# New instruction orders at twelve waits of a two-layer mLSTM and latent-attention encoder step

## What was changed

The same work is done; what moves is its order, and in four places which engine does it.

1. **Beginning.** SP issues the key slab first, then two gate DMAs and not five; POOL copies the gate columns that the other three brought (`gate_places`). ACT makes the key slab's high part between the second and third `row_square`, and takes in row 3 instead of DVE. POOL splits the key slab first. DVE builds the first diagonals ahead of `take_in(2)`, and `normed` of group 0 reads `rstd` from its PSUM bank.
2. **Mixers' slab loads.** The fourth slab of the next pair and the fourth latent slab are issued ahead of SP's wait for the chain (`chain_done`).
3. **Rotary product.** POOL's `kr` product (L620) waits for the third pair's `hn_ready` (DVE L2455). The latent slabs' splits stand behind it on POOL.
4. **Attention set-up.** Blocks of maxima move between the sample's scores; ACT copies the transposed probabilities in two halves (L1885), and `q_head(1)` waits for each by itself.
5. **First head.** `q_rope_part(1)` (DVE L2508) goes ahead of the wait `ss_wide`.
6. **Heads' end.** After the last scores DVE makes `mix_lo` 3 to 6, then `finish(7, 1)`, then `mix_lo` 7; POOL's second out slab waits for seven mixed tiles, not five.
7. **First FFN tile.** In the last group `side_by_side` runs k = 4 to 7 for the first bank set and then for the second.
8. **FFN's end.** Three adds of 1408 columns behind the last half round (L2830) become six of 704 columns inside the last two half rounds, each behind a drain.
9. **Between layers.** ACT, not POOL, makes the gate slab's high part; `post_rstd(y, 1)` moves up past one `new_x_square` and three `sum_square`.

```diff
@@ SP: the loads
-                for dst, src, n in ((0, COL_G, 16), (64, COL_KR, 32)) if l else \
-                        ((0, COL_G, 8), (32, COL_G + 8, 8), (64, COL_KR, 32), (96, COL_KR + 16, 16), (112, COL_KR, 16)):
...
+                def gate_slab():
...
+                    for dst, src, n in ((0, COL_G, 16), (64, COL_KR, 32)):
...
                 for i, _, _ in FIRST_PAIR:
                     pair_slab(0, i)
+                    if l == 0 and i == 1:
+                        gate_slab()
...
-                    for i in range(3):
+                    for i in range(4):
                         pair_slab(p + 1, i)
                     sp.wait_ge(chain_done, l * PAIRS + p + 1)
-                    pair_slab(p + 1, 3)
                     store_states(p)
@@ POOL
+            def gate_split(l):
+                pool.wait_ge(key_hi, 2 * l - 1)
+                hi, lo = slab_parts(0, 0, SLAB)
+                pool.tensor_tensor(lo, RAW[:, 0:SLAB], hi, ALU.subtract).then_inc(slab_ready[0], 1)
...
                 if l == 0:
-                    first_split(0)
                     first_split(1)
                     pool.wait_ge(first_loaded, FIRST)
+                    gate_places(0)
+                    pool.drain().then_inc(gate_placed, 1)
+                    first_split(0)
...
                 pool.wait_ge(u_split, l + 1)
+                pool.wait_ge(hn_ready, (l * PAIRS + PAIRS - 1) * 3)
...
-                pool.wait_ge(mix_ready, l * KT + KT - 3)
+                pool.wait_ge(mix_ready, l * KT + KT - 1)
                 plain_split(l, 1, RAW_OUT[1], 1, 1, SLAB_OUT[1])
@@ PE
+                beside = 4 if z % 2 and n == NG - 1 else k1
+                steps = [(k, s) for k in range(k0, beside) for s in range(2)] + [(k, s) for s in range(2) for k in range(beside, k1)]
...
+                            if k == 0 and halves:
+                                pe.wait_ge(pt_oc_hi, l * 4 + n + 1)
@@ ACT
-            for c in range(3):
+            for c in range(2):
                 row_square(c)
+            slab_hi(1)
+            row_square(2)
             act.wait_ge(first_loaded, FIRST)
             row_rsqrt(0)
             take_rstd(0)
             slab_hi(0)
-            slab_hi(1)
+            take_in(3)
             hi_part(0, 0, 0)
...
-                        act.activation(PTT.rearrange("p (t c) -> p t c", t=8)[:, :, 0:P], by(PS[:, 0:SEQ], 8), ACT.Copy)
+                        act.activation(PTT.rearrange("p (t c) -> p t c", t=8)[:, 0:4, 0:P], by(bank(0, BANK), 4), ACT.Copy).then_inc(pt_oc_hi, 1)
+                        act.activation(PTT.rearrange("p (t c) -> p t c", t=8)[:, 4:8, 0:P], by(bank(1, BANK), 4), ACT.Copy)
...
                     new_x_square(z, 0, 2)
+                    post_rstd(y, 1)
                     sum_square(2, 1)
+                    new_x_square(z, 0, 3)
                     sum_square(2, 2)
-                    new_x_square(z, 0, 3)
                     sum_square(2, 3)
-                    post_rstd(y, 1)
@@ DVE
+                elif n == 0:
+                    rs = bank(5, TG)
...
-            for c in range(3):
-                take_in(c)
+            take_in(0)
+            take_in(1)
             diagonals(0)
-            take_in(3)
+            take_in(2)
...
+                q_rope_part(1)
                 dve.wait_ge(ss_wide, l + 1)
...
+                dve.wait_ge(s_ready, (l + 1) * HEADS * NB)
+                for k in range(3, KT - 1):
+                    mix_lo_part(k)
                 finish(HEADS - 1, 1)
-                for k in range(3, KT):
-                    mix_lo_part(k)
+                mix_lo_part(KT - 1)
...
+                    def first_products(tiles, n):
+                        if ended:
+                            dve.drain()
+                            dve.tensor_tensor(pair(Y, tiles, n), pair(Y, tiles, n), by(EP[:, 2 * j * TG:2 * (j + 1) * TG], 2), ALU.add)
...
-                dve.drain()
-                for k, n in ((0, 1), (4, 0), (4, 1)):
-                    dve.tensor_tensor(quarter(Y, k, n), quarter(Y, k, n), by(EP[:, :], 4), ALU.add)
+                half_round(l * ROUNDS + 2 + 4 * (BODIES - 1), 0, True)
+                half_round(l * ROUNDS + 3 + 4 * (BODIES - 1), 1, True)
```

More of the change, by code:

```diff
@@ L823, in side_by_side @@
             def side_by_side(l, z, n, slabs, k0=0, k1=KT):
-                for k in range(k0, k1):
-                    if k % 2 == 0:
-                        pe.wait_ge(h_part, z * 12 + n * 4 + k // 2 + 1)
[L828 to L833, removed]
+                beside = 4 if z % 2 and n == NG - 1 else k1
+                steps = [(k, s) for k in range(k0, beside) for s in range(2)] + [(k, s) for s in range(2) for k in range(beside, k1)]
+                last = [None, None]
+                for k, s in steps:
+                    slot, use, store = slabs[s]
+                    if k % 2 == s == 0:
+                        pe.wait_ge(h_part, z * 12 + n * 4 + k // 2 + 1)
+                    if n == 0 and k == 0:
+                        wait_slab(l, slot, use)
+                    wh, wl = slab_parts(store, k * P, (k + 1) * P)
+                    last[s] = three(bank(3 * s + n, TG), wh, wl, part(HH, k, n), part(HL, k, n), k == 0, k == KT - 1)
                 if n == NG - 1 and k1 == KT:
@@ L1026, in _, with q_head @@
                 latent_squares(1)
-                def q_head(h, between=None):
+                def q_head(h, between=None, halves=False):
                     for k in range(2):
@@ L1179, in _ @@
                             pe.matmul(out, QA[:, k * 256 + e * P:k * 256 + (e + 1) * P], CT[:, k * T + n * TG:k * T + (n + 1) * TG], start=k == 0, stop=False)
+                        if e == 1 and n == 2:
+                            max_blocks(0, 8, 10, (6, 7))
                         if n == NG - 1:
@@ L1191, in _ @@
                             pe.wait_ge(rows_known_hi, l * 2 + 1)
-                        j = 2 * (3 * e + n)
-                        max_blocks(0, j, j + 2, (6, 7))
-                pe.wait_ge(pt_oc_hi, l * 3 + 1)
-                q_head(1)
+                        if e == 0:
+                            max_blocks(0, 2 * n, 2 * n + 2, (6, 7))
+                        elif n:
+                            max_blocks(0, 4 * n + 2, 4 * n + 4, (6, 7))
+                q_head(1, halves=True)
                 turn_max(0, 6)
@@ L2145, in _ @@
                 y, z = 2 * l + 1, 2 * l + 2
-                for m in range(KT):
+                for m in range(4):
+                    sum_square(0, m)
+                if l < LAYERS - 1:
+                    act.wait_ge(gate_placed, l + 2)
+                    act.wait_ge(slab_free[0], (l + 1) * SPLIT_USES[0] + 1)
+                    act.activation(slab_parts(0, 0, SLAB)[0], RAW[:, 0:SLAB], ACT.Copy).then_inc(key_hi, 1)
+                for m in range(4, KT):
                     sum_square(0, m)
@@ L2240, in normed @@
                 dve.drain()
+                rs = group(RS, n)
                 if z:
                     dve.wait_ge(pre_rs, (z - 1) * 3 + n + 1)
+                elif n == 0:
+                    rs = bank(5, TG)
                 for j in range(4):
                     for k in (2 * j, 2 * j + 1):
-                        e = dve.scalar_tensor_tensor(out=part(SQX, k, n), in0=part(X, k, n), scalar=gain(l, which, k), in1=group(RS, n),
+                        e = dve.scalar_tensor_tensor(out=part(SQX, k, n), in0=part(X, k, n), scalar=gain(l, which, k), in1=rs,
                                                      op0=ALU.mult, op1=ALU.mult)
@@ L2568, in _ @@
                 sample_max(0)
-                max_parts(0, 4, 8, (6, 7))
+                max_parts(0, 4, 6, (6, 7))
                 sample_probs(0)
-                max_parts(0, 8, 10, (6, 7))
+                max_parts(0, 6, 10, (6, 7))
                 sample_max(1)
```

44 lines of the change are left out of this document (24 added, 20 removed).

## The program it belongs to

```
h = rmsnorm(x, g_pre_mix)                              # per layer
qm, km, vm, om, gates, cq, ckv, kr = split(h @ w_in)   # ONE projection
hm   = mLSTM(qm, km, vm, gates)   # 8 heads of 64, chunks of 64, head norm, sigmoid(om)
q    = rmsnorm(cq, g_q_norm) @ w_uq                    # latent attention, 8 heads
k, v = split(rmsnorm(ckv, g_kv_norm) @ w_ukv);  kr = rope(kr)
attn = softmax(mask(q_nope k^T + rope(q_rope) kr^T) * scale) v
x = x + rmsnorm(concat(hm, attn) @ w_out, g_post_mix)
gate, up = split(rmsnorm(x, g_pre_ffn) @ w_ffn_in)     # 2816 wide
x = x + rmsnorm((silu(gate) * up) @ w_ffn_out, g_post_ffn)
```

## Where the time went without the edit

| | us |
|---|---|
| Three runs | 2842.4 median, 2840.3 to 2845.33 |
| The profiled execution | 2844.76 |
| Its span, first to last instruction | 2843.0 |
| Busy: PE, DVE, POOL, ACT | 2802.2, 1619.3, 1483.8, 997.8 |
| Mean granted TensorE clock | 0.998 |

### Profiler output for the unedited kernel

How to read it: one execution, slowest core, us unless ns; L and a number is a source line. 1 busy time by engine, 2 the same in 40 slices (tenths; PEclk the granted TensorE clock), 3 DMA queues, 4 the chain that set the end, 5 groups by cost and what they waited for, 6 DMA issues and landing times.

```text
span 2843.0 us, 45482 instructions
## 1 busy us (share of the span) xinstructions
PE 2802.2 (99%) x16881; PEld 2625.9 (92%) x16881; DVE 1619.3 (57%) x2173; ACT 997.8 (35%) x1935; POOL 1483.8 (52%) x1188
## 2 busy tenths in 40 slices
PE   8999999999999999999999999999999999999998
PEld 7999977788999999999889999777989999999997
DVE  7533346656765556555793334365477556655557
ACT  4222345423233333333442224345141333333334
POOL 2222233243478888888522323422424888888782
PEclk9999999999999999999999999999999999999999
DMA  5222210021211111111322112100321111111113
GB/s 173 46 41 39 34 38 1 1 100 44 99 45 45 54 50 44 59 44 44 112 94 53 32 32 39 33 1 8 113 84 38 52 53 44 59 44 44 52 52 137
DMA packets 208445, 154.77 MB, mean 54 GB/s; under 512 B 37736, under 2 KB 191992, under 8 KB 207552
## 3 DMA queue, kind: packets, MB, share of 16 engines
q1 hardware_dynamic: 195536, 113.59, 15.1%
q10 hardware_dynamic: 12784, 39.46, 3.6%
HBM read 128.43 MB, written 24.59 MB: 54 GB/s over the span
## 4 chain that ended last, share of the span: by engine, by line
PE 47%; POOLq 19%; POOL 13%; issue 12%; DVE 5%; ACT 3%; DVEq 1%; ACTq 0%; DMA 0%
PE acc L793 8%; PE acc L797 7%; PE acc L796 7%; POOL slab_lo L709 5%; PE acc L1238 4%; POOLq L726 3%; POOLq L721 3%; POOLq L716 3%; POOL slab_raw L727 2%; POOLq L730 2%; POOLq L733 2%; POOLq L736 2%; POOLq L739 2%; PE acc L761 2%; PE acc L763 2%
## 5 line engine op out<-in xcount | busy, mean ns | idle before, releaser
L709 POOL TENSOR_TENSOR slab_lo<-slab_raw,slab_hi 128x512 fp32r<-128x512 f32 (+1 forms) x376 | 415.0, 1113 | 99.8 <-ACT slab_hi L2013 64.8
L568 POOL TENSOR_TENSOR slab_hi<-slab_raw,ones 128x1024 fp32r<-128x1024 f32 x63 | 124.9, 1982 | 643.3 <-PE acc L793 417.6
L793 PE MATMUL acc<-act_hi,slab_hi 128*128 128x352 f32 x1296 | 425.5, 328 | 4.8 <-DVE act_lo L2595 3.3
L797 PE MATMUL acc<-act_lo,slab_hi 128*128 128x352 f32 x1296 | 417.0, 322 | 0.0
L796 PE MATMUL acc<-act_hi,slab_lo 128*128 128x352 f32 x1296 | 416.1, 321 | 0.0
L2013 ACT ACTIVATE slab_hi<-slab_raw 128x512 fp32r<-128x512 f32 (+1 forms) x372 | 193.4, 544 | 393.1 <-DMA slab_raw<-in_w_ffn_in 156.5
L1373 PE MATMUL acc<-act_hi,slab_hi 128*128 128x352 f32 x992 | 322.1, 325 | 0.9 <-ACT small_lo_f L2045 0.5
L1376 PE MATMUL acc<-act_hi,slab_lo 128*128 128x352 f32 x992 | 318.2, 321 | 0.0
L1377 PE MATMUL acc<-act_lo,slab_hi 128*128 128x352 f32 x992 | 317.6, 320 | 0.0
L2808 DVE TENSOR_TENSOR branch<-acc,branch 128x704 f32<-128x704 f32 x288 | 256.9, 892 | 88.2 <-PE acc L1441 74.0
L709 POOL TENSOR_TENSOR small_lo<-slab_raw,small_hi 128x256 fp32r<-128x256 f32 (+1 forms) x224 | 219.0, 981 | 110.6 <-ACT small_hi L2013 77.0
(11 more groups left out here) (523 smaller groups left out, 7151.9 us busy)
## 6 DMA issues: line engine op xcount, KB each, us to landing
slab_raw<-in_w_ffn_in SPq DMA_DIRECT2D x152, 256.0 KB, 3.0
slab_raw<-in_w_in SPq DMA_DIRECT2D x40, 512.0 KB, 4.7
slab_raw<-in_w_ffn_out SPq DMA_DIRECT2D x80, 256.0 KB, 2.5
x_spill<-residual ACTq DMA_DIRECT2D x2, 4224.0 KB, 11.5
residual<-x_spill ACTq DMA_DIRECT2D x2, 4224.0 KB, 12.6
f_spill<-residual ACTq DMA_DIRECT2D x2, 4224.0 KB, 13.2
slab_raw<-in_w_out SPq DMA_DIRECT2D x16, 512.0 KB, 4.6
slab_raw<-in_w_ffn_in SPq DMA_DIRECT2D x12, 512.0 KB, 3.6
```

The source lines that it names most:

```text
L568: pool.tensor_tensor(hi, raw, ONES[:, 0:1].broadcast_to([P, SLAB]), ALU.mult)
L709: pool.tensor_tensor(lo, QUAD[q][:, c0:c1], hi, ALU.subtract).then_inc(unit_ready, 1)
L793: mm = pe.matmul(out, wh, HH[:, x], start=k == 0, stop=False)
L797: mm = pe.matmul(out, wh, HL[:, x], start=False, stop=k == KT - 1)
```

## Measured

Run time went down by 0.6%.

The changed kernel takes 2826.49 us (median of five runs, 2825.49 to 2828.43) beside 2842.11 (2840.3 to 2845.33) for the kernel before: ratio 0.994, 95% interval 0.9929 to 0.9952. That is 15.6 us less; 17.7 were forecast, and the median was to be 2824.7 us, with a range of 2816 to 2834. The profiled execution took 2825.68 us with a span of 2823.9, so the two profiled executions differ by 19.1 us and the medians by 15.6.

The account below looks back on a forecast made before the run. PE, busy 2802.2 of 2843.0 us, was taken as the bound. Terms summing to -17.7 us take the profiled execution from 2844.8 to 2827.1 and the median from 2842.4 to 2824.7 us; range 2816 to 2834.

Parts of the forecast that it names:

- The sum: Whole kernel: nine terms, from the beginning to between layers, add up to -17.7 us.
- head norm: Before the head transposes: two PE waits of 0.6 us go once POOL's rotary product waits, 1.5 us to be won.
- first head: First head: DVE's rotary part no longer waits for the sample, removing two PE waits of 0.8 us; -1.9 us.
- heads' end: Heads' end: four low parts ahead of the last finish remove PE's 3.3 us wait, POOL's slab may start later; -3.6 us.
- the beginning: Kernel start: the first activation part comes earlier and PE starts 3.9 to 4.4 us earlier; taken as -3.9 us.
- the FFN's end: FFN's end: six adds inside half rounds, from -2.9 us if all hidden to +1.9 if held; taken as 0.
- the idle time in front of the third row square as cover for the key slab's high part: Beginning, on ACT: the high part fits into idle time ending at 10.23; each us the slab lands too late costs one.
- The rival that the slab holds ACT: Beginning: key slab landing at 15 us makes the term +1.7, not -3.9; total 2830 us, chance 0.12.
- Mixers' slab loads: Mixers, layer 1: issuing the slab earlier keeps its split off DVE's chain and removes a 1.4 us PE wait; -1.6 us.
- Rotary product: Rotary product: 1.5 us won, but the latent slab's split queued behind it on POOL costs 3.2; net +1.7 us.
- Clock: Lower-clock stretches behind removed waits: half of 1.7 us counted at attention set-up, 1.3 of 1.7 between layers.
- Attention and between layers: Attention set-up, probabilities copied in halves: -2.5 us; between layers, earlier post_rstd removes DVE's and PE's waits: -4.1; both include clock.

Follow-up runs that it names:

- the first experiment: Changed kernel with POOL's rotary product no longer waiting for the third pair's hn_ready; span 2824.6 us against the changed kernel's 2823.9.
- the 18 passes: Nine traces, two layers each, of the changed kernel and variants leaving its six adds unaltered; one add took 1.8 to 2.0 us in nine passes, 0.89 in nine.

## Looking back

### Why the prediction was right, point by point

**The sum** (-17.7) was near, 15.6 by medians and 19.1 between the profiled executions, and most terms hold within 0.5 us: head norm, first head, heads' end, first FFN tile. Their method was the same, a wait of PE's list plus 0.17 for the restart, and each wait vanished. The restart was a little small: at the heads' end a wait of 1.66 us was worth 1.94. That the whole came so near is in part luck: the beginning fell short by 2.1 us without the clock, and the FFN's end by 0.9, while most other terms came out 0.2 to 0.5 us better than forecast.

**Beginning.** PE's start came 2.7 us earlier, not 3.9. The step that failed is the idle time in front of the third row square as cover for the key slab's high part: the slab landed at 11.1, 9.4 us after its issue. The rival that the slab holds ACT was right in kind and too large in price. How much of the 1.2 us that were missing hangs on this slab is shown only in part: with ACT's and POOL's order both mended PE starts at 20.16, 0.7 us earlier, and then waits for rows of x. Two things were not in the sum. The stretch at the lower clock behind 24 us did not come (1.5 us by the starts of one matmul, 28.37 before and 24.14 after), which made up for the shortfall; and the second diagonals came 1.2 us too late for PE, which took 0.9 back.

**Mixers' slab loads.** The amount was there, the cause wasn't: the wait hung on one late landing, and putting the loads back brings no wait. That the term was right in size is luck of the execution that was profiled.

**Rotary product.** Forecast +1.7, measured +1.9, by the mechanism named: 277.23 + 2.46 + 1.90 + 2.35 and three hand-overs. This was the one place where a wait was added, and asking what stands behind it in its queue gave the price to 0.4 us.

**Clock.** I counted 0.9 + 1.3 us of clock as won by removing waits. In the profiled execution both falls were absent, but with the wait back the clock stayed up, and it fell in other executions at places that their own edits don't touch. These terms belong to the executions, as far as the runs show, and not to the change. Without them the forecast would have been -15.5; the two profiled executions differ by 14.4 without the kernel before's three falls (1.5, 1.8 and 1.4 us by the starts of the matmuls). The medians' 15.6 holds an unknown number of falls on both sides.

**Heads' end.** The total was right; that POOL's slab may start later at no cost was wrong in itself: it costs nothing only behind DVE's new order, where it starts at 583.08.

**FFN's end.** Zero was forecast, +0.9 measured. The prediction had both cases, all six adds free and all held; what happens is that one of them is held or not by which engine starts first, and the profiled execution had it held in both layers (1.92 and 2.03 us). Over the 18 passes the six adds come out within 0.2 us per layer of the wide ones, so the zero holds on average. But some 0.8 us of PE's waits per layer remain even when DVE is first: three adds of 704 don't fit where they were put, next to DVE's other adds. The row of idle places was right, and using them (two of three adds) wins 5.1 us in the stage against this execution, and 2.8 against one in which DVE comes first both times.

**Attention and between layers.** Without the clock, -2.1 and -3.3 by the ledger, beside -1.6 and -2.8 as forecast. What is left at the set-up is a wait for DVE's L2599, 1.3 us in two.

### What to carry to other kernels

When a wait is added to an engine's ordered stream, read the idle time that it creates and what stands behind it: here 20 us of idle POOL stood before a split that PE needed, and one moved line gave 3.6 us. When an extra instruction is put beside an engine's others, put it where that engine's own timeline shows a gap, not beside the data that it uses. And a single trace's late landing or clock fall is not yet a cost of the order of instructions: put the old order back and see whether it returns. Where two engines that hold each other up start within 0.2 us of one another, read the same place in several executions before the difference is called a gain or a loss.

### What the runs showed of the hardware

The granted clock fell (to 0.93 or 0.94 over a window of 24 us) in some executions and not in others of nearly the same program: in nine of the twelve variants, and not in the other three nor in the changed kernel's profiled execution. Each time it was at 1.2 GHz for about 3.4 us; in the variants this began between 404 and 423 us, between 1793 and 1820 us, or, once, at 16 us, also in a window in which PE was busy for 24.00 of 24 us (the row of 1800 to 1824 under the first experiment); the cause is open. A DVE add with both operands in SBUF (128x704) and a POOL subtraction (128x512) that start within 0.24 us of each other took 0.89 and 1.90 to 2.06 us when DVE was first, and 1.79 to 2.03 and 1.28 to 1.30 when POOL was, in 18 of 18 cases. A slab of 512 KB landed 3.6 us after its issue in one execution and 8.2 in another, with the same stores beside it.
